# Rounded operand and rest stored tile by tile in SBUF, early operand split and late scaling in the first stages, half-row score products

### Which function is being tuned?

```python
mem_kv = rms_norm(mem, mem_norm_g) @ mem_w_kv          # 1024 -> 1024, keys and values
for i in range(2):
    x = x + 0.5 * swiglu(rms_norm(x, ffn1_norm_g[i]), ffn1_w_in[i], ffn1_w_out[i])
    ...mixer (mlstm for i = 0, windowed attention with 16 heads of 64 for i = 1), memory heads...
    x = x + 0.5 * swiglu(rms_norm(x, ffn2_norm_g[i]), ffn2_w_in[i], ffn2_w_out[i])
# then a second model on the result: a mixer with latent and differential attention
# (two score sets of 64 rows for each head), a convolved FFN, a mixer with dilated
# attention, a convolved FFN

def rms_norm(x, g):
    y = x * lax.rsqrt(jnp.mean(x * x, axis=-1, keepdims=True) + EPS)
    return y * g

def swiglu(x, w_in, w_out):
    gate, up = jnp.split(x @ w_in, 2, axis=-1)
    return (jax.nn.silu(gate) * up) @ w_out             # hidden width 2816
```

### What was edited?

- The operand buffers `xr` and `hid_r` are laid out tile by tile: rounded part of tile k, then its rest, so that the 512-column pass reads 512 neighbouring elements. Every view into them is moved accordingly.
- In the memory stage the operand of `mem` is gain * mem, split at once (`early_hi_act`, `early_lo_dve`) and put into the FFN's hidden buffer; keys are scaled when they leave PSUM (`take`), values by a column of inverses. The operand of the first FFN is formed from x in the same way during that stage, and the first FFN joins the late-scaled ones. The first weight unit is loaded ahead of `mem`, the second ahead of `x`.
- In the windowed and the differential attention the heads of a job are ordered by half, and a score product reads only the 64 rows of its half instead of 128 rows against zero-padded keys.

```diff
-LATE_SCALED = ("mix_a", "ffn2_0", "ffn1_1", "mix_b", "ffn2_1", "mix_e", "mix_o")
+LATE_SCALED = ("ffn1_0", "mix_a", "ffn2_0", "ffn1_1", "mix_b", "ffn2_1", "mix_e", "mix_o")
...
 def mm_wide(pe, bank, w_hi, w_lo, x_both, x_hi, k, ks):
 
-    both, left = bank.rearrange("p (a t) -> p a t", t=T), bank[:, 0:T]
+    left = bank[:, 0:T]
     if k % 2 == 0:
-        pe.matmul(both, w_hi, x_both, start=k == 0, stop=False)
+        pe.matmul(bank, w_hi, x_both, start=k == 0, stop=False)
         return pe.matmul(left, w_lo, x_hi, start=False, stop=k == ks - 1)
     pe.matmul(left, w_lo, x_hi, start=False, stop=False)
-    return pe.matmul(both, w_hi, x_both, start=False, stop=k == ks - 1)
+    return pe.matmul(bank, w_hi, x_both, start=False, stop=k == ks - 1)
...
-                last = mm_wide(pe, bank, *block(c, u, i), c.h_both[:, :, k, :], c.hhi[:, k * T:(k + 1) * T],
+                last = mm_wide(pe, bank, *block(c, u, i), c.h_both[:, k, :], c.y_hi[:, k, :],
                                k, NF)
...
-def hidden_slice(turn, j):
+def hidden_slice(turn, j, rest):
 
-    return slice(j * T, (j + 1) * T) if turn is None else bass.ds(turn * (4 * T) + j * T, T)
+    at = 2 * j * T + rest * T
+    return slice(at, at + T) if turn is None else bass.ds(turn * (8 * T) + at, T)
...
 def memory_pe(c, cnt):
+    feature_tiles_pe(c, cnt, 0, 2, KD, c.y_hi, c.y_lo, (c.xlo_ready, 1))
+    cnt.xn += KD
+    feature_tiles_pe(c, cnt, 1, 2, KD, c.y_hi, c.y_lo)
     norm_sum_pe(c, cnt)
-    feature_tiles_pe(c, cnt, 0, 2, KD, c.xhi, c.xlo, (c.xlo_ready, 1))
+    banks = [next_bank(c, cnt), next_bank(c, cnt)]
+    token_unit_pe(c, 2, banks, 4 * P, KD, KD // 2, 0, c.y_hi, c.y_lo)
+    c.pe.wait_ge(c.const_in, c.constants)
+    inverse_columns_pe(c, cnt)
+    token_unit_pe(c, 3, banks, 4 * P, KD, KD // 2, 1, c.y_hi, c.y_lo)
+
+
+def early_hi_act(c, cnt, dst, src, gain):
+
+    for k in range(KD):
+        if src is c.mem and k % 2 == 0:
+            c.act.wait_ge(c.mem_in[k // 2], 16)
+        c.act.activation(dst[:, k, :], src[:, k, :], ACT.Identity, scale=c.gains[:, gain + k:gain + k + 1]).then_inc(c.xhi_ready, 1)
     cnt.xn += KD
...
+def early_lo_dve(c, cnt, dst, src, hi, gain):
+
+    for k in range(KD):
+        c.dve.wait_ge(c.xhi_ready, cnt.xn + k + 1)
+        c.dve.scalar_tensor_tensor(dst[:, k, :], src[:, k, :], c.gains[:, gain + k:gain + k + 1],
+                                   hi[:, k, :].bitcast(F32), ALU.mult, ALU.subtract).then_inc(c.xlo_ready, 1)
...
+def memory_act(c, cnt, gain, x_gain):
     split_below(split_hi, c, cnt, 1)
-    inverse_act(c, cnt)
-    rounded_act(c, cnt)
+    early_hi_act(c, cnt, c.y_hi, c.mem, gain)
+    split_below(split_hi, c, cnt, 2)
+    all_squares_act(c, cnt, c.mem)
     split_below(split_hi, c, cnt, 3)
     c.act.wait_ge(c.x_in, 16)
-    all_squares_act(c, cnt, c.x)
+    early_hi_act(c, cnt, c.xhi, c.x, x_gain)
     split_below(split_hi, c, cnt, 4)
     inverse_act(c, cnt)
-    split_below(split_hi, c, cnt, 5)
-    c.act.wait_ge(c.unit_done, 4)
-    rounded_act(c, cnt)
+    all_squares_act(c, cnt, c.x)
     split_below(split_hi, c, cnt, 6)
...
 def memory_dve(c, cnt, gain, x_gain):
+    split_below(split_lo, c, cnt, 1)
+    early_lo_dve(c, cnt, c.y_lo, c.mem, c.y_hi, gain)
+    split_below(split_lo, c, cnt, 2)
     all_squares_dve(c, cnt)
-    split_below(split_lo, c, cnt, 1)
+    split_below(split_lo, c, cnt, 3)
+    early_lo_dve(c, cnt, c.xlo, c.x, c.xhi, x_gain)
+    split_below(split_lo, c, cnt, 4)
     inverse_dve(c, cnt)
-    normed_dve(c, cnt, c.mem, gain)
-    split_below(split_lo, c, cnt, 3)
-    c.dve.wait_ge(c.x_in, 16)
+    for i in range(2):
+        take(c, cnt, i, pair(c.mem_k, i), slice(0, 2 * T))
     all_squares_dve(c, cnt)
-    for i in range(2):
-        copy_out(c, cnt, i, pair(c.mem_k, i))
+    inverse_columns_dve(c, cnt)
     split_below(split_lo, c, cnt, 5)
-    inverse_dve(c, cnt)
-    normed_dve(c, cnt, c.x, x_gain)
+    c.dve.wait_ge(c.unit_done, 4)
     for mt in range(2):
-        copy_out(c, cnt, 3, c.mem_v[:, mt, :])
...
-                    h = 2 * i + r
-                    scores.append((h * w, w, [(b.q[:, i0 + i, blk * P:(blk + 1) * P], b.kz[:, r, 0:w])]))
+                    h, half = r * pairs + i, slice(r * B_HD, (r + 1) * B_HD)
+                    scores.append((h * w, w, [(b.q[half, i0 + i, blk * P:(blk + 1) * P], b.kz[half, r, 0:w])]))
...
-            scores = [((2 * (h - h0) + r) * w, w, [(e.dq[:, h, q], e.dk[:, 2 * h + r, 0:w])])
+            scores = [((r * heads + h - h0) * w, w, [(e.dq[halves[r], h, q], e.dk[halves[r], 2 * h + r, 0:w])])
...
         x_both = sb("xr", 2 * KD * T, F32R)
-        c.xhi2, c.xlo2 = x_both[:, 0:KD * T], x_both[:, KD * T:2 * KD * T]
-        c.xhi, c.xlo = cube(c.xhi2, T), cube(c.xlo2, T)
-        c.x_both = x_both[:, :].rearrange("p (a k t) -> p a k t", a=2, t=T)
+        c.x_both = cube(x_both, 2 * T)
+        c.xhi, c.xlo = c.x_both[:, :, 0:T], c.x_both[:, :, T:2 * T]
...
+            load_unit(c, 0, None)
             for k in range(0, KD, 2):
                 sp.dma_start(c.mem[:, k:k + 2, :], h["mem"][:, k:k + 2, :]).then_inc(c.mem_in[k // 2], 16)
-            load_unit(c, 0, None)
-            sp.wait_ge(c.mem_in[KD // 2 - 1], 16)
+            load_unit(c, 1, None)
             sp.dma_start(c.x, h["x"]).then_inc(c.x_in, 16)
-            for u in range(1, len(dict(STAGE_UNITS)["mem"])):
+            for u in range(2, len(dict(STAGE_UNITS)["mem"])):
                 load_unit(c, u, None)
```

More of the change, by code:

```diff
@@ L167, in block, with first_products_pe @@
     return c.whi[:, u % SPLIT, s], c.wlo[:, u % SPLIT, s]
-def first_products_pe(c, cnt, banks, u, ready, late, groups=None):
+def first_products_pe(c, cnt, banks, u, ready, late, groups=None, operands=None):
+    x_hi, x_lo = operands or (c.xhi, c.xlo)
     for k in range(KD):
@@ L178, in first_products_pe @@
             if len(banks) == 2:
-                last = mm_wide(c.pe, banks[half], *w, c.x_both[:, :, k, :], c.xhi[:, k, :], k, KD)
+                last = mm_wide(c.pe, banks[half], *w, c.x_both[:, k, :], c.xhi[:, k, :], k, KD)
             else:
                 last = mm3(c.pe, banks[0][:, half * T:(half + 1) * T], *w,
-                           c.xhi[:, k, :], c.xlo[:, k, :], k == 0 and half == 0, k == KD - 1, skip=True)
+                           x_hi[:, k, :], x_lo[:, k, :], k == 0 and half == 0, k == KD - 1, skip=True)
         for g, (first, n) in enumerate(groups or ()):
@@ L392, in ahead_hi_act @@
     c.act.wait_ge(c.xn_ready, cnt.xn - cnt.unscaled + n + 1 + step)
-    c.act.activation(c.xhi2[:, s], c.xn2[:, s], ACT.Copy).then_inc(c.xhi_ready, 1)
+    c.act.activation(c.xhi[:, n, :], c.xn2[:, s], ACT.Copy).then_inc(c.xhi_ready, 1)
 def ahead_dve(c, gain, n, turn):
@@ L406, in ahead_lo_dve @@
     c.dve.wait_ge(c.xhi_ready, cnt.xn + n + 1 + step)
-    c.dve.tensor_tensor(c.xlo2[:, s], c.xn2[:, s], c.xhi2[:, s].bitcast(F32), ALU.subtract).then_inc(c.xlo_ready, 1)
+    c.dve.tensor_tensor(c.xlo[:, n, :], c.xn2[:, s], c.xhi[:, n, :].bitcast(F32), ALU.subtract).then_inc(c.xlo_ready, 1)
 def ffn_pe(c, cnt, name, wide):
@@ L431, in up @@
                     if wide:
-                        last = mm_wide(pe, banks[half], *w, c.x_both[:, :, k, :], c.xhi[:, k, :], k, KD)
+                        last = mm_wide(pe, banks[half], *w, c.x_both[:, k, :], c.xhi[:, k, :], k, KD)
                     else:
@@ L481, in ffn_act @@
     late = name in LATE_SCALED
-    if late:
-        inverse_act(c, cnt)
-    elif name != "ffn1_0":
-        inverse_act(c, cnt)
+    inverse_act(c, cnt)
+    if not late:
         rounded_act(c, cnt)
@@ L503, in rounded @@
         act.wait_ge(c.hid_ready, NF * cnt.ffn + j + 1 + step)
-        act.activation(c.hhi[:, hidden_slice(turn, j)], c.hid[:, j % 2, :], ACT.Copy).then_inc(c.hid_hi_ready, 1)
+        act.activation(c.h_flat[:, hidden_slice(turn, j, 0)], c.hid[:, j % 2, :], ACT.Copy).then_inc(c.hid_hi_ready, 1)
     def hidden(j, turn):
@@ L565, in ffn_dve @@
     late = name in LATE_SCALED
-    if not late and name != "ffn1_0":
+    if not late:
         inverse_dve(c, cnt)
@@ L576, in rest @@
         dve.wait_ge(c.hid_hi_ready, NF * cnt.ffn + j + 1 + step)
-        s = hidden_slice(turn, j)
-        dve.tensor_tensor(c.hlo[:, s], c.hid[:, j % 2, :], c.hhi[:, s].bitcast(F32),
-                          ALU.subtract).then_inc(c.hid_lo_ready, 1)
+        hi, lo = c.h_flat[:, hidden_slice(turn, j, 0)], c.h_flat[:, hidden_slice(turn, j, 1)]
+        dve.tensor_tensor(lo, c.hid[:, j % 2, :], hi.bitcast(F32), ALU.subtract).then_inc(c.hid_lo_ready, 1)
     def gate(j, step):
@@ L735, in feature_tiles_pe @@
             if t == 0:
-                last = first_products_pe(c, cnt, [bank], u, ready, late, groups)
+                last = first_products_pe(c, cnt, [bank], u, ready, late, groups, (x_hi, x_lo))
             continue
@@ L872, in prob_block @@
 def prob_block(c, job, slot, b):
[L874 to L878, removed]
```

(77 more changed lines are left out.)

### Where does the old version spend its time?

The page is one execution under the profiler, slowest core; times in us unless marked ns, Lnnn a source line. Parts: engine busy times, 40 slices in busy tenths (PEclk is TensorE's granted clock), DMA queues, the critical chain, the costliest instruction groups (busy, mean ns, idle before and its releaser), DMA issues.

```text
span 1770.3 us, 29141 instructions
## 1 busy us (share of the span) xinstructions
PE 1680.7 (95%) x10774; PEld 1504.5 (85%) x10774; DVE 1225.9 (69%) x2011; ACT 946.7 (53%) x1634; POOL 14.2 (1%) x20
## 2 busy tenths in 40 slices
PE   6999999899999999998899999889999999889997
PEld 5888897698888888887888889768999888689986
DVE  6666656667777777676677776757787666477775
ACT  5555453555555555556565554355665443356653
POOL 1000000000000000000000001000000000000000
PEclk9999999999999999999999999999999999999999
DMA  7454563245546554551355456305554653145542
GB/s 280 167 190 146 191 220 117 90 168 198 186 147 216 190 190 148 193 175 54 106 208 188 158 178 237 96 12 191 180 177 147 212 191 106 42 145 187 175 157 96
DMA packets 47793, 285.60 MB, mean 161 GB/s; under 512 B 6045, under 2 KB 6941, under 8 KB 24529
## 3 DMA queue, kind: packets, MB, share of 16 engines
q1 hardware_dynamic: 45072, 278.94, 45.0%
q10 hardware_dynamic: 2240, 4.67, 0.7%
q0 software_dynamic: 384, 0.68, 0.1%
HBM read 283.22 MB, written 1.05 MB: 161 GB/s over the span
## 4 chain that ended last, share of the span: by engine, by line
PE 87%; DVE 7%; ACT 4%; issue 2%; DMA 1%; ACTq 0%; DVEq 0%
PE ps_gemm L150 33%; PE ps_gemm L158 15%; PE ps_gemm L161 15%; PE ps_gemm L160 8%; PE ps_gemm L159 8%; DVE s_wlo L90 2%; PE ps_gemm L893 1%; PE ps_s L893 1%; ACT s_whi L81 1%; PE ps_gemm L918 1%; PE ps_sum L200 1%; PE ps_gemm L890 0%; PE ps_sum L842 0%; ACT s_work L941 0%; PE ps_gemm L1281 0%
## 5 line engine op out<-in xcount | busy, mean ns | idle before, releaser
L90 DVE TENSOR_TENSOR s_wlo<-s_wraw,s_whi 128x1024 fp32r<-128x1024 f32 (+3 forms) x604 | 625.2, 1076 | 402.1 <-ACT s_whi L81 402.0
L81 ACT ACTIVATE s_whi<-s_wraw 128x1024 fp32r<-128x1024 f32 (+3 forms) x602 | 534.1, 935 | 413.1 <-PE ps_gemm L161 206.8
L150 PE MATMUL ps_gemm<-s_xr,s_whi 128*128 128x256 f32 x2192 | 401.3, 286 | 8.0 <-DVE s_xr L379 4.4
L150 PEld LDWEIGHTS ps_gemm<-s_xr,s_whi 128*128 128x128 f32 x2192 | 343.7, 193 | 13.8 <-issue 9.6
L150 PE MATMUL ps_gemm<-s_xr,s_wlo 128*128 128x256 f32 x1096 | 310.8, 284 | 0.0
L158 PE MATMUL ps_gemm<-s_xr,s_whi 128*128 128x512 f32 x704 | 278.6, 397 | 4.9 <-DVE s_mem_v L796 3.1
L161 PE MATMUL ps_gemm<-s_xr,s_whi 128*128 128x512 f32 x704 | 278.2, 396 | 0.0
L150 PEld LDWEIGHTS ps_gemm<-s_xr,s_wlo 128*128 128x128 f32 x1096 | 211.0, 193 | 0.0
L161 PE MATMUL ps_gemm<-hid_r,s_whi 128*128 128x512 f32 x528 | 208.3, 394 | 0.0
L158 PE MATMUL ps_gemm<-hid_r,s_whi 128*128 128x512 f32 x528 | 207.8, 393 | 0.0
L160 PE MATMUL ps_gemm<-s_xr,s_wlo 128*128 128x256 f32 x704 | 196.9, 280 | 0.0
(11 more groups left out here) (371 smaller groups left out, 2186.9 us busy)
## 6 DMA issues: line engine op xcount, KB each, us to landing
s_wraw<-in_stream_dram SPq DMA_DIRECT2D x178, 1024.0 KB, 4.8
s_wraw<-in_stream_dram SPq DMA_DIRECT2D x96, 704.0 KB, 4.0
s_wraw<-in_stream_dram SPq DMA_DIRECT2D x16, 768.0 KB, 4.3
s_wraw<-in_stream_dram SPq DMA_DIRECT2D x14, 512.0 KB, 3.3
s_room<-in_o_bias_dram ACTq DMA_DIRECT2D x1, 1536.0 KB, 8.4
s_room<-in_mem_dram SPq DMA_DIRECT2D x4, 256.0 KB, 4.6
s_x<-in_x_dram SPq DMA_DIRECT2D x1, 1024.0 KB, 6.2
s_room<-in_e_alibi_dram ACTq DMA_DIRECT2D x1, 1024.0 KB, 6.0
```

What stands on the lines that cost most here:

```text
L81: c.act.activation(c.whi[:, slot, s], c.wraw[:, raw, s], ACT.Copy).then_inc(c.hi_ready, 1)
L90: last = c.dve.tensor_tensor(c.wlo[:, slot, s], c.wraw[:, raw, s], c.whi[:, slot, s].bitcast(F32), ALU.subtract)
L150: last = pe.matmul(out, a, b, start=start and i == 0, stop=stop and i == 2, skip_group_check=skip)
```

### How fast was the old version?

| | before |
|---|---|
| median of 3 runs | 1774.23 us |
| profiled execution, its time | 1772.08 us |
| profiled execution, its span | 1770.3 us |
| TensorE (PE) busy | 1680.7 us, 95% |
| VectorE (DVE) busy | 1225.9 us, 69% |
| ScalarE (ACT) busy | 946.7 us, 53% |
| chain that ended last | PE 87%, DVE 7%, ACT 4%, issue 2%, DMA 1% |
| 512-column passes with two separate operand halves (L158, L161) | 704 + 704 on `s_xr`, 528 + 528 on `hid_r` |
| score products of the windowed attention (L893, `s_room,s_xn`) | 56 into `ps_s`, 40 into `ps_gemm`, 275 to 503 ns each |
| PE busy, first 20 us | 5.68 us |
| PE busy, 40 to 50 us | 6.63 us |
| granted PE clock, 50 to 60 us | 0.83 (1.00 before and behind) |

### What was expected?

The prediction took TensorE to bound the kernel (95% busy, 87% of the chain of waits); 14 us from the start, 7 us from wide passes and 1 us from scores sum to 22 us, giving 1752 us, between 1740 and 1766.

### Did it help?

Run time stayed within half a per cent, down by 0.48%.

| | before | after |
|---|---|---|
| median of 5 runs | 1774.65 us (1772.87 to 1776.59) | 1767.36 us (1764.02 to 1768.22) |
| ratio after/before | | 0.9952, 95% interval 0.9938 to 0.9967 |
| span of the profiled execution | 1770.3 us | 1766.4 us |
| PE busy / DVE busy / ACT busy | 1680.7 / 1225.9 / 946.7 us | 1681.5 / 1234.3 / 947.1 us |

The ratio is estimated from the runs themselves and is not the quotient of the two medians. By the ratio the change is worth 8.5 us (0.48% of 1774.65), by the medians 7.3 us; 22 us were forecast. The two profiled executions are only 3.9 us apart. The one before had a mean granted clock of 0.990, where its other runs on record had 0.984 to 0.989, and the one after had 0.986, so the stages have to be compared one by one.

What follows compares the result with a forecast made beforehand.

Steps and rivals of the forecast that it cites:

- the start: Kernel start to first FFN: FFN's first product near 38 us, about 12.5 us saved, plus roughly 1.5 us of clock; term 14 us.
- the layout: Wide 512-column passes: reading neighbouring elements saves 3 ns each over 2464 passes, 7 us, though maybe nothing or 12.
- the scores: Attention score products on half rows: about 100 short products and the differential ones, mostly between softmax steps; 1 us saved.
- the low clock behind: Behind the pause before the first FFN: granted clock of 0.83 for 10 us should go, saving roughly 1.5 us.
- The forecast for the first product: Memory stage: constants near 6.8 us, then one weight split and one operand tile; first product near 10.6 us, 5 us earlier.
- the sum of six splits and 32 tile operations on VectorE: Before the first FFN: splits of 2.36 us and tile operations of 0.43 us, about 28 us in all, plus take-outs.
- The strongest way to be slower: Half-height products drain TensorE at row changes and late scaling's multiply (22 units of 0.4 us) hits the path: about 1781 us; slower 0.04.

### Why the forecast had the direction right and more than twice the gain

**Outcome and main cause.** The change makes the kernel 8.5 us faster (ratio 0.9952, interval 0.9938 to 0.9967). With the early operands, late scaling and load order alone it took 1770.26 us against 1775.03 us, 5.9 us less; with the half-row score products alone 1771.81 us, 2.8 us less; with the tile-by-tile layout alone 1773.53 us, ratio 0.9996, no difference. The product of the three ratios is 0.9947, the whole change has 0.9952. The main cause is the first part. In the traces TensorE starts 1.75 us earlier, and the first FFN gains 3.7 us more: it no longer stops for 3.07 us between its first two weight units, with a low clock behind the stop. The half-row scores come second. The forecast was 22 us: 14 from the start, 7 from the layout, 1 from the scores. The amounts are those by the ratios; by the medians the three parts are 4.8, 3.2 and 1.5 us and the whole 7.3 us.

**Start: the direction right, the wait misread (14 us forecast, 5.9 us measured).** This is the step that failed most. The forecast took 50.76 us as the first product of the first FFN, read all that lies ahead of it as a pause, and let the product come at 38 us: 12.5 us saved, and 1.5 us for the low clock behind. But 50.76 us, the longest entry of that line in the chain, is the FFN's second unit. The windows and the timeline of TensorE before show the first:

```profile
41.71:50.70 8.99, 5.97 (x32) 0.98 0.23 98
50.70:56.30 5.60, 5.54 (x24) 0.73 0.84 312
```

```profile
41.71 0.47 PE L158 MATMUL ps_gemm<-s_xr,s_whi 128*128 128x512 f32 x1 [1.06 <-DVE s_xr L379]
...
47.29 0.40 PE L161 MATMUL ps_gemm<-s_xr,s_whi 128*128 128x512 f32 x1
50.76 0.76 PE L158 MATMUL ps_gemm<-s_xr,s_whi 128*128 128x512 f32 x1 [3.07 <-DVE s_mem_v L796]
```

(A windows line gives the stretch, its length, PE's busy time with its products, the granted clock, the DMA share and GB/s.) All 32 products of the first unit ran between 41.71 and 47.7 us, near full pace, as operand tiles came. What could be won behind them was the 3.07 us of idle time and the low clock of 0.73 that followed, not 12.5 us. A unit takes 5.58 us in the steady stretch of the kernel after (20 units from 52.18 to 163.74 us); this is work that the forecast counted as a pause. That TensorE is busy for 6.63 us of the 10 us from 40 to 50 us was a sign of it. The trace adds up: from the first FFN's first product to the first of its downward half it took 127.5 us before (41.71 to 169.24), which is 22 units of 5.58 us and 4.8 us of pause and low clock; it takes 123.8 us after (39.96 to 163.74), 22 units and 1.1 us. With the first product of the FFN 1.75 us earlier that makes 5.5 us, as the FFN's last product has it (231.9 to 226.4 us).

**The forecast for the first product (10.6 us) missed the wait for the constants.** They were assumed to land at 6.8 us as before. With the new order of loads they landed at 9.7 us, and the first product came at 13.76 us. They land at 9.3 to 9.7 us in all four traces with the new order and at 6.8 to 7.0 us in the three with the old one, each time 0.2 us behind the large transfer that was issued at the same moment; 1.5 MB had then been issued in the new order, 768 KB in the old. The order was not changed alone. With the first split put ahead of that wait the first product came at 10.70 us, and the FFN's first product at 37.1 us, close to the 38 us forecast. So the wait was worth 2.9 us at the FFN's first product, and the sum of six splits and 32 tile operations on VectorE was a fair estimate for a kernel without it.

**In the changed kernel VectorE was not the path.** The forecast has VectorE's work set the start of the first FFN. The chain of the changed kernel runs through TensorE from 13.76 us to that start, because its products stand 213 ns apart until 19.4 us, and 120 ns behind. With nine unused products ahead of the first real one the fast pace comes at 14.4 us, VectorE is the path, and the FFN starts at 38.8 instead of 39.96 us. The forecast had no term for the slow pace.

**A new loss of about 1 us was not foreseen.** With late scaling the inverse of the norm comes only once the FFN runs, and with ScalarE's table load (1.28 us) it stands ahead of the split of the third unit's weights. TensorE begins the third unit at 52.18 us, 12.2 us behind its first FFN product, where two units take 11.2 us. About half of this 1.0 us is a stop:

```profile
51.46 0.39 PE L161 MATMUL ps_gemm<-s_xr,s_whi 128*128 128x512 f32 x1
52.18 0.47 PE L158 MATMUL ps_gemm<-s_xr,s_whi 128*128 128x512 f32 x1 [0.33 <-DVE s_work L615]
```

These two starts are 0.72 us apart, where 0.23 us is the pace. Another 0.24 us are the two products of the norm's sum (44.98 to 45.22 us).

**Part of the difference between the two profiles is there by the run, not by the change.** The granted clock behind the 3.07 us pause was 0.73 in the trace before, 0.70 with the half-row scores alone and 1.00 with the layout alone, with the same pause in all three; the first FFN then ended at 231.9, 232.2 and 230.2 us. So the 1.5 us forecast for this are a cost that came in two of three profiled executions, and it lies in the 5.5 us that the two profiles show.

**Layout: wrong (7 us forecast, none measured).** The forecast read 3 ns for a split read of 512 columns as the difference between 229.5 ns and 227 ns for contiguous passes at another place of the kernel. With the layout alone two whole FFNs with 1056 wide passes took 372.4 us, as against 372.4 to 372.8 us with the old layout, and six wide and six narrow passes took 2.09 us in both. The comparison itself was loose: the kernel after shows the very products that had taken 227 ns, the contiguous passes of the memory stage, at 232 ns, more than the split passes had taken (six from 28.97 to 30.36 us):

```profile
28.97 0.62 PE L150 MATMUL ps_gemm<-s_whi,hid_r 128*128 128x512 f32 x2
...
30.36 0.63 PE L150 MATMUL ps_gemm<-s_whi,hid_r 128*128 128x512 f32 x2
```

"SBUF — State Buffer" of the Trainium skill, under "Door 1: The DMA port swizzle", speaks of 16-byte lines as the grain at which strides cost. Two stretches of 1 KB each fit that rule, and the equal times agree with it.

**Scores: undersized (1 us forecast, 2.8 us measured).** Sixteen half-row products went from 107 to 68 ns each, as one of each half run side by side, and the windowed-attention stage went from 130.4 to 130.8 us without them to 127.0 to 127.1 us in every trace that has them. The forecast had no price for a product and took their place between softmax steps as a reason why they would count little. TensorE's own saving on the six jobs of that stage, 3.6 us by an estimate from two of them, arrives whole: the stage is 3.5 us shorter. The forecast also counted the products of the differential attention beside "about 100" that already hold them: 64 are the windowed attention's and 32 the differential attention's.

**The strongest way to be slower did not happen.** Going from 128 to 64 rows did cost time, 0.1 us to the first pair and 0.1 us to the second, but less than the side-by-side products save, and the multiply that late scaling adds left VectorE off the path in the steady part of the FFN, where a unit takes 5.58 us. With the early stages alone the kernel was still 5.9 us faster. (The forecast's price for this way, 1781 us, is also not its own sum: 22 units of 0.4 us on 1774 us are 1783 us.)

### What carries over to other kernels?

When a stage's start is read from the chain of waits, look in the timeline at what the engine did just before: a unit that ran in pieces, or was merged into other entries, may already be done, and only the idle time behind it can be won. A difference of one per cent between two forms of an instruction at two places is no price for the form, until the same form measured at both places agrees better than that. When a large load is put first, check every small load that shares the time with it, and let work that doesn't need those wait for its own data only.

### What did the runs show of the hardware?

- A wide product of 512 columns costs the same from one stretch of 2 KB in a partition or from two of 1 KB, to within 0.5 ns a pass (two FFNs with 1056 of them took 372.3 to 372.9 us over seven traces, with no order by layout).
- Two products of 64 rows, one on each half, start 7 ns apart, and pairs of 128 columns follow each other every 112 ns, as single full-height products do. Each change of height adds some 0.1 to 0.2 us.
- In this kernel a small transfer lands with the large ones issued ahead of it on another queue. The last small constant (0.5 KB, issued at 1.69 us) lands 0.17 to 0.23 us behind the large transfer that is issued at 1.68 us, in all seven traces. With the old order that one is the third of four loads of 256 KB, 768 KB in all, and the constant lands at 6.8 to 7.0 us; with the new order it stands behind 1 MB of weights and two such loads, 1.5 MB in all, and the constant lands at 9.3 to 9.7 us. The 1 MB alone is there at 5.9 to 6.1 us.
- The profile gives the granted clock as 1.00 over the first 20 us, while products of 256 columns stood 213 ns apart up to 19.4 us in the kernel after. The trace has no record of the clock ahead of 19.4 us in that kernel, and none ahead of 14.3 us with the extra products, so there the 1.00 is not a measurement; the distance between starts is the safer reading at the start of a kernel. Nine small products ahead of the first real one brought it to 120 ns from the sixth real product on.
